# A two-layer decoder trunk: preparation of operands in the opening, and places of the state update, output and norm steps in the schedule

## What was changed

Five things. In the opening, `N_SOON` goes from 3 to 2; the rescaling of F tiles 2 and 3 moves from ahead of the main list into it, and block remainder 5 comes right after the norm products; the odd-numbered `h_rest` subtractions of the first norm move from VectorE to GpSimd; a small Sqrt on ScalarE ahead of the squares is left out, and ScalarE's first two gates no longer wait for the first two F evictions; the squares of the other half (`x_sq`) hang on tiles 1 to 4 and no longer on 8 to 11. In phase IA the norm steps of the second half are listed ahead of the `lev` steps of the same tile. In phase IB the state update `upd` of half 1 moves from index 24 to 22, and `out` from 27 to 25. In phase D0A the steps `r_sum` and `r_spr` of half 1 come one tile earlier.

```diff
--- before.py
+++ after.py
@@ -47,7 +47,7 @@
 GEMM_BANKS = 2
 FIRST_BANKS = (0, 1, 3, 4, 2, 7)
 N_FIRST = 4
-N_SOON = 3
+N_SOON = 2
 EVICT = {"F": "a", "Q": "d", "I": "a", "V": "a", "QA": "a", "K": "a", "G": "d", "O": "a", "U": "d", "D": "d"}
 IB_CUT = 18
 
@@ -115,6 +115,9 @@
     put("IA", 1, "norm_sum", 3, 1)
     for p in range(6):
         put("IA", 1 + p, "post", 3, 1, p)
+    put("IA", 13, "norm_sum", 0, 1)
+    for p in range(5):
+        put("IA", 14 + 2 * p, "pre", 0, 1, p)
     for G in range(GROUPS):
         for g in range(2):
             i = 9 + 4 * G + 2 * g
@@ -125,9 +128,6 @@
     for G in range(GROUPS):
         for g in range(2):
             put("IA", 9 + 4 * G + 2 * g, "lev", 0, G, g)
-    put("IA", 13, "norm_sum", 0, 1)
-    for p in range(5):
-        put("IA", 14 + 2 * p, "pre", 0, 1, p)
     put("IA", 18, "bias_in", 0, 0)
     put("IA", 18, "bias_in", 0, 1)
     put("IA", 25, "state_in", 0)
@@ -192,18 +192,21 @@
         for g in range(2):
             put(*late[10 + 4 * G + 2 * g], "lev", 1, G, g)
     put("OA", 7, "k_t", 1)
+    put("IB", 22, "upd", 1)
     put("IB", 18, "norm_sum", 1, 0)
     put("U0A", 1, "v_store", 1)
     for p in range(6):
         put("IB", 18 + p, "post", 1, 0, p)
-    put("IB", 24, "upd", 1)
-    put("IB", 27, "out", 1)
+    put("IB", 25, "out", 1)
     put("IB", 24, "bias_in", 1, 0)
     put("IB", 24, "bias_in", 1, 1)
     for p in range(5):
         put("IB", 24 + (p + 1) // 2, "pre", 2, 0, p)
     put("IB", 26, "norm_sum", 2, 0)
     put("IB", 25, "k_store", 1)
+    put("D0A", 0, "r_sum", 1)
+    put("D0A", 1, "r_spr", 1, 0)
+    put("D0A", 2, "r_spr", 1, 1)
     put("U0A", 0, "state_out")
     span = [("U0A", i) for i in range(8)] + [("D0A", i) for i in range(8)]
     for u in range(8):
@@ -212,9 +215,6 @@
         put(*span[1 + u], "sc", 1, u)
     put("U0A", 3, "bias_in", 1, 2)
     put("U0A", 5, "bias_in", 1, 3)
-    put("D0A", 1, "r_sum", 1)
-    put("D0A", 2, "r_spr", 1, 0)
-    put("D0A", 3, "r_spr", 1, 1)
     put("D0A", 3, "a_sq", 1)
     put("D0A", 4, "a_sum", 1)
     put("D0A", 6, "a_spr", 1, 0)
@@ -241,6 +241,8 @@
         l = o.l
         if name in ("norm_sum", "post") and which[0] == 3 and which[1] == 1:
             if l == 0:
+                if name == "post" and which[2] < 4:
+                    here.append(("x_sq", 0, 1, which[2]))
                 continue
             l = l - 1
         if which[:2] == [0, 0] and name in ("norm_sum", "pre"):
@@ -254,8 +256,6 @@
         if o.i == 1:
             here.insert(0, ("first_sum", 0))
             here.append(("rel", 0))
-        if 8 <= o.i < 12:
-            here.append(("x_sq", 0, 1, o.i - 8))
         if o.i == 3:
             here.append(("rel_row", 0))
         if o.i == 5:
@@ -754,6 +754,9 @@
 
             for v in range(1, RING):
                 rest(v)
+            for c in range(1, KC, 2):
+                pool.wait_ge(S["h_hi"], c + 1)
+                V.tensor_tensor(hl[0][:, c, :], first_x[:, c, :], hh[0][:, c, :].bitcast(F32), ALU.subtract).then_inc(S["h_odd"], 1)
             table = {"lev": lev, "wide": wide, "s_upd": s_upd, "kc_own": kc_own, "r_spr": r_spr, "a_spr": a_spr}
             for o in outs:
                 steps(o, table)
@@ -816,7 +819,7 @@
                         act.wait_ge(S["nap"], scaled_before(m) + c + 1)
                         A.activation(hh[h][:, c, :], (acc[h] if m else first_x)[:, c, :], ACT.Copy).then_inc(S["h_hi"], 1)
 
-            uses = [(S["ev_a"], outs[0].evn), (S["ev_a"], outs[1].evn)]
+            uses = [None, None]
             gates = [0]
             ups = [0]
 
@@ -1011,7 +1014,6 @@
             for p in range(1, 4):
                 x_high(p)
             high(1)
-            A.activation(rn[:, 0:1], eps[:], ACT.Sqrt)
             for p in range(4):
                 x_sq(0, 0, p)
             high(2)
@@ -1454,6 +1456,8 @@
                                                ALU.mult, ALU.mult).then_inc(S["nap"], 1)
                 if p:
                     for c in (2 * p - 2, 2 * p - 1):
+                        if m == 0 and c % 2:
+                            continue
                         dve.wait_ge(S["h_hi"], 8 * (4 * l + k + h) + c + 1)
                         done = S["h_odd" if c % 2 else "h_even"]
                         if k == 2:
@@ -1481,6 +1485,8 @@
                     dve.wait_ge(S["gate"], n_gate[0])
                     dst = (qq if o.kind == "Q" else gg)[o.h][:, o.k, :]
                     V.tensor_tensor(dst, src, tmp[:, gate_slot[o.n], 0:n], ALU.mult).then_inc(S["ev_d"], 1)
+                elif o.n in (2, 3):
+                    f_scaled(o)
                 elif o.kind == "U":
                     k = n_up[0]
                     if o.k == 0 and o.tile == 0:
@@ -1800,12 +1806,8 @@
                 f_scaled(o)
             for p in range(5):
                 pre(0, 0, 0, p)
-                if p == 1:
-                    rest(RING)
-            for o in outs[2:N_FIRST]:
-                f_scaled(o)
-            rest(RING + 1)
-            rest(RING + 2)
+                if p in (1, 4):
+                    rest(RING + p // 4)
 
             table = {"x_sq": x_sq, "norm_sum": norm_sum, "post": post, "pre": pre, "rel": rel, "q_odd": q_odd, "q_rise": q_rise,
                      "lev": lev, "upd": upd,
```

## What the kernel has to compute

```python
h = rms_norm(x, g_mix_pre)
proj = h @ w_in                    # (T, 1024) x (1024, 3584)
q, f, i, g, qa, ka, va = split(proj)
rec, s_new = hgrn2_mixer(q, f, i, g, lb, g_rec_out, s0)   # f = lb + (1-lb)*sigmoid(z), chunkwise recurrence
attn = rms_norm(attention(qa, ka, va), g_attn_out)        # three dilated windows, relative bias
x = x + rms_norm(concat(rec, attn) @ w_out, g_mix_post)
h = rms_norm(x, g_mlp_pre)
u = square(relu(h @ w_up))         # (1024, 4096)
x = x + rms_norm(u @ w_down, g_mlp_post)
```

## Baseline

| | before |
|---|---|
| median of 3 runs | 1579.48 us (1577.58 to 1581.49) |
| profiled execution | 1577.58 us, span 1575.7 us |
| TensorE busy | 1531.6 us, 97% |
| TensorE weight load busy | 1459.7 us, 93% |
| VectorE busy | 1024.8 us, 65% |
| ScalarE busy | 801.0 us, 51% |
| GpSimd busy | 120.5 us, 8% |
| mean granted TensorE clock | 0.997 |

### Its profile

The page is one execution under the profiler, slowest core; times in us unless marked ns, Lnnn a source line. Parts: engine busy times, 40 slices in busy tenths (PEclk is TensorE's granted clock), DMA queues, the critical chain, the costliest instruction groups (busy, mean ns, idle before and its releaser), DMA issues.

```text
span 1575.7 us, 29819 instructions
## 1 busy us (share of the span) xinstructions
PE 1531.6 (97%) x11984; PEld 1459.7 (93%) x11984; DVE 1024.8 (65%) x1788; ACT 801.0 (51%) x1421; POOL 120.5 (8%) x160
## 2 busy tenths in 40 slices
PE   6999999999999999999899999999999999999996
PEld 6998789998999999999899987899889999999996
DVE  6874768765557656345988557877555775653576
ACT  7446654565445544134664465545645454541442
POOL 2220124000000000000002100420000000000000
PEclk9999999999999999999999999999999999999999
DMA  6644744453454556335543467344435545552443
GB/s 217 202 154 164 262 168 143 152 156 106 134 164 147 184 178 185 96 119 159 150 150 131 153 222 254 116 135 150 152 107 152 158 149 185 187 162 82 145 148 114
DMA packets 83236, 247.88 MB, mean 157 GB/s; under 512 B 8691, under 2 KB 26483, under 8 KB 82972
## 3 DMA queue, kind: packets, MB, share of 16 engines
q1 hardware_dynamic: 83100, 245.98, 49.2%
HBM read 234.13 MB, written 14.44 MB: 158 GB/s over the span
## 4 chain that ended last, share of the span: by engine, by line
PE 81%; DVE 10%; ACT 3%; DMA 3%; issue 2%; SPq 1%; DVEq 0%; ACTq 0%
PE ps L1072 65%; PE ps L1069 6%; DVE w_rest L1398 3%; PE ps L1132 3%; DMA kc<-kcT 2%; DVE reg L1437 1%; PE ps L1269 1%; PE ps L1282 1%; PE ps L1297 1%; ACT w_high L767 1%; DVE x L1441 1%; DMA bias<-rel_scratch 1%; DVE norm_every L1422 1%; DVE square_sum L1411 1%; DVE s_in L1670 0%
## 5 line engine op out<-in xcount | busy, mean ns | idle before, releaser
L1072 PE MATMUL ps<-h_high,w_rest 128*128 128x320 f32 (+1 forms) x1888 | 567.6, 301 | 4.6 <-DVE w_rest L1398 2.4
L1072 PE MATMUL ps<-h_rest,w_high 128*128 128x320 f32 (+1 forms) x1888 | 558.2, 296 | 0.0
L1072 PE MATMUL ps<-h_high,w_high 128*128 128x320 f32 (+1 forms) x1888 | 558.2, 296 | 0.0
L767 ACT ACTIVATE w_high<-w_raw 128x1024 fp32r<-128x1024 f32 x384 | 402.1, 1052 | 222.5 <-PE ps L1072 221.9
L1398 DVE TENSOR_TENSOR w_rest<-w_raw,w_high 128x1024 fp32r<-128x1024 f32 x380 | 471.0, 1244 | 33.9 <-ACT w_high L767 33.8
L1072 PEld LDWEIGHTS ps<-h_high,w_rest 128*128 128x128 f32 x1888 | 358.0, 190 | 19.3 <-issue 14.1
L1072 PEld LDWEIGHTS ps<-h_rest,w_high 128*128 128x128 f32 x1888 | 358.2, 190 | 0.5
L1072 PEld LDWEIGHTS ps<-h_high,w_high 128*128 128x128 f32 x1888 | 358.1, 190 | 0.0
L1072 PE MATMUL ps<-u_high,w_rest 128*128 128x320 f32 (+1 forms) x1024 | 305.5, 298 | 3.8 <-DVE u_rest L1519 2.0
L1072 PE MATMUL ps<-u_high,w_high 128*128 128x320 f32 (+1 forms) x1024 | 303.1, 296 | 0.0
L1072 PE MATMUL ps<-u_rest,w_high 128*128 128x320 f32 (+1 forms) x1024 | 303.1, 296 | 0.0
(11 more groups left out here) (203 smaller groups left out, 1665.4 us busy)
## 6 DMA issues: line engine op xcount, KB each, us to landing
w_raw<-w SPq DMA_DIRECT2D x384, 512.0 KB, 3.6
kc<-kcT SPq DMA_DIRECT2D x16, 512.0 KB, 8.5
vc<-vc SPq DMA_DIRECT2D x16, 512.0 KB, 7.5
s_in<-s SPq DMA_DIRECT2D x8, 512.0 KB, 6.4
ss<-s_in SPq DMA_DIRECT2D x8, 512.0 KB, 5.8
bias<-rel_scratch SPq DMA_DIRECT2D x8, 512.0 KB, 5.4
rel_scratch<-rel_row SPq DMA_DIRECT2D x1, 2560.0 KB, 11.7
bias<-rel_scratch SPq DMA_DIRECT2D x8, 256.0 KB, 5.3
```

The lines of the kernel that those rows point to most:

```text
L767: A.activation(whi[:, v % RING], raw[:, v % RING], ACT.Copy).then_inc(S["w_hi"], 1)
L1072: last = pe.matmul(ps[:, bank, 0:n], wt[:, slot, c, :], xt[:, c, :], **flags)
```

## A guess before measuring

TensorE, busy 1531.6 of 1575.7 us, was taken to set the end nearly everywhere. Opening +1.7 and projection ends -3.6 gave -1.9 us, from 1579.5 to 1577.6; predicted 1577.8, between 1573.9 and 1581.8.

## On the chip

Slower: a run takes 0.54% more time than it did.

The changed kernel takes 1589.32 us (1587.67 to 1590.41, five runs) against 1581.24 us before (1577.58 to 1583.28, five runs): ratio 1.0054, 95% interval 1.0038 to 1.0070. It is slower by 0.5%; 1577.8 us had been forecast. What follows accounts for the pair of profiled executions. They lie further apart than the medians, 1590.21 against 1577.58 us, because the one before is the fastest of its runs; and one execution among the experiments, 2472.85 us long at a granted clock of 0.557, is in no ratio.

A forecast was written before the change was run, and what follows sets the result against it.

The forecast's parts named there:

- The opening ends 1.7 us later.: Opening: third weight remainder near 41.2 us, fourth near 44.5 against 43.03; TensorE's wait grows to some 5 us, ending 1.7 later.
- The slow cadence: After the 5 us opening pause, matmuls begin 0.27 instead of 0.15 us apart; 19 cost 2.3 us; kept outside the sum.
- GpSimd's four subtractions: Opening: four h_rest subtractions (0.4 us each) go to GpSimd, so the second remainder ends near 31.5 instead of 34.4 us.
- the second Q tile 1.3 us earlier: Opening: with the second remainder ready sooner, TensorE gets about 1.3 us back.
- Moving the output and norm steps only reorders work with slack.: Moved output and norm steps: claimed to reorder work with slack only; no time in the sum.
- The update fills the wait and gives 1.8 us per layer.: End of each layer's first input projection: update matmuls fill TensorE's 2.1 us wait, returning 1.8 us per layer, 3.6 together.
- The chance of a loss: Whole kernel: chance of a slower time 0.08, against 0.75 within 0.3% and 0.17 faster by over 0.3%.
- strongest case: Strongest way to a slower end: slow matmuls after the opening pause, and the update fails to fill the wait: 1583.5 us.

## Afterwards

### Why the prediction was wrong: a term that was missing, one mis-sized, and one that came back as another wait

**The main cause of the slower time** is the opening. With N_SOON at 2 and the rescaling of the third F tile in the main list, the third weight remainder stands on VectorE behind the F arithmetic. TensorE pauses for 4.7 us, and comes back at a granted clock of 0.56: 24 matmuls take 5.97 us where they take 3.5 at full clock. With the whole opening put back the kernel took 1581.82 us, ratio 1.0013 to the kernel before where the change has 1.0054, so the opening is about three quarters of the loss. That order alone, set into the kernel before, made a pause of 4.0 us, a clock of 0.53 and 1582.37 us against 1579.14, ratio 1.0018: by itself it accounts for about a third of the loss. In the changed kernel VectorE came to this order 2.1 us later (35.8 instead of 33.7 us), through a later norm and GpSimd's subtractions beside it, and with the squares of the other half in between it took 1.8 us longer; what each of these costs in time was not measured apart. The second cause is the order of the norm and `lev` steps, told below; putting it back gave 0.22%. The two shares add up to more than the loss, which intervals of 0.1 to 0.16% each way allow.

**"The opening ends 1.7 us later."** This step failed by its size. The mechanism, one long pause for the third remainder, was right and the size was not; the fourth Q tile started 8.2 us later (51.27 against 43.08 us). Of the 6.5 us that were missing, 4.1 are that the third remainder, put at 41.2 us, came at 45.3, and 2.4 are the slow tile behind the pause. Between the second weight remainder of the opening and the third the forecast had 9.7 us and the changed kernel 9.5, so the work in between, the squares with it, was judged well. The whole lateness stands ahead: the second one was put at 31.5 us and came at 35.8. Three terms failed, the first two missing from the sum and the third with the wrong sign:
- The slow cadence was priced (2.3 us) but kept out of the sum, as a rival. It was the case: the slow tile cost 2.4 us. The Trainium skill, TensorE: Matmul & The Clock Gate, Part 1, says that the gate has the two levels 1.2 and 2.4 GHz and sets the one by how busy the array has been; the trace agrees, with 1.00 over the tile ahead of the pause and 0.56 over the tile behind it. The longest pause of the kernel before, once running, was 2.1 us; a forecast that more than doubles it should have the slow tile in its sum.
- The Sqrt that was taken out had no term in the sum; the norm was left where it stood. It had loaded ScalarE's table at 12.58 us, while the squares that follow had to wait for VectorE anyway (the last four squares start at 16.6 us in both kernels); without it the load of 1.28 us stands at 20.72 us, ahead of the norm, and the norm's reciprocal starts 1.4 us later (22.58 against 21.18 us). The Trainium skill, ScalarE: Activation LUTs, What ACT_TABLE_LOAD costs, gives about 1283 ns for the load itself; the trace has 1.28 us.
- GpSimd's four subtractions were taken as 1.6 us saved on VectorE. Beside them a pair of VectorE's products took 2.25 instead of 1.01 us, and the second remainder 1.88 instead of 1.21 us. With the four back on VectorE that remainder ended at 34.8 instead of 35.8 us, so handing them over cost 1.0 us and saved nothing. The Trainium skill, SBUF — State Buffer, section "SBUF: two separate sides", says that a VectorE operation with two SBUF inputs and a GpSimd one that reads SBUF exclude each other for their whole length; the longer times agree in direction, and no run here shows the lock itself. The third remainder too came 1.0 us earlier with the four put back, and the time was the same, 1589.13 us: a real effect that did not reach the end.

The forecast also had the second Q tile 1.3 us earlier; it came 2.4 us later. The tile ahead of it waited twice for `h_rest` subtractions, 1.1 and 0.8 us (0.2 and 0.6 us with the four back on VectorE), and twelve of its matmuls ran at a granted clock of 0.50. That did not move the end by itself, as the pause behind it took up the difference. So it was partly luck that the length of the pause came out right (4.7 for some 5 us): it began and ended some 4 us later than forecast.

**"Moving the output and norm steps only reorders work with slack."** This step failed. In the first projection (IA) the norm products of the other half now stand ahead of the `lev` work of the same tile. ScalarE waited 2.44 us for such a product with the `q_mov` copies behind it, and TensorE waited 1.61 us for those copies, in each of two layers. With those steps listed behind again the kernel took 1584.85 us, ratio 1.0032 instead of 1.0054, about 3.5 us. In the MLP the recurrence's norm step (`r_spr`), listed one tile earlier, made TensorE wait 1.15 us in each layer for banks that VectorE had yet to free; that cost 0.2 us where the clock held and 1.8 us in layer 1, where it fell. All engines walk one list in order, so a step listed earlier delays every later step on every engine that it touches, also where TensorE was never idle before.

**"The update fills the wait and gives 1.8 us per layer."** The first half was right: the wait at the first V tile fell from 2.1 to 0.4 us. The gain was not kept. VectorE's share of the update (2.65 us) now stood ahead of the square sums; ScalarE waited for these with its eviction of the last K tile behind them, and TensorE waited 1.3 us for that bank, in each of two layers. The forecast had followed VectorE's update up to the remainder ahead of it and not on to what stood behind it. With the moves in IB and D0A alone the kernel took 1578.9 against 1579.14 us, ratio 0.9997 (0.9987 to 1.0006). The 1.6 us that the traces show for layer 1 are another matter: there the kernel before had a slow tile (16 slow matmuls behind its 2.1 us pause), and the changed one, with the pause cut, has none at that place. It has one later in the same layer, behind a wait of 1.15 us, which took as much away again.

**The chance of a loss** was given as 0.08, with 1583.5 us as its strongest case. That case had the slow tile at its right size (2.3 us, measured 2.4) and the lost gain of the update. It lacked the 4.1 us by which the third remainder came later, and the norm order in the first projection.

What stays open: how much of the time each remaining part of the opening costs, the late norm, the squares moved to tiles 1 to 4 and GpSimd's subtractions. With the order of remainders put back in the changed kernel the fourth Q tile still started at 46.6 us, 3.5 us later than before, behind a pause of 2.2 us, and the time was 1586.23 us. The Sqrt and the squares were not tried by themselves.

### What to carry to other kernels

When TensorE is busy 97% of the time, a schedule change can lose far more than it can win, and a pause has to be charged twice: its length, and the slow matmuls that may follow it (1.5 to 2.9 us here, behind pauses of 1.15 to 5.7 us). When a step is moved in a list that several engines walk, look on each of them for what now stands behind it, most of all for a short copy or eviction that frees a bank or feeds TensorE behind an operation that waits for another engine. A table load is cheap only where its engine would have waited anyway. An operation handed to GpSimd has to be charged for what it does to VectorE's operations beside it.

### What the runs showed of the hardware

A granted clock of about half was found behind pauses far shorter than the 4.7 us one, and not each time. In the changed kernel it followed a wait of 1.15 us in the MLP of layer 1 (0.51 over the next 3.5 us) and not the same wait in layer 0 (1.00), and it stood at 0.50 around two waits of 1.1 and 0.8 us in the opening. With the opening put back it stood at 0.50 from 211.05 to 214.46 us, and the last wait before that, which ended at 209.59 us, was 0.6 us long. In the kernel before, the pause of 2.1 us at the end of the first projection was followed by a full-speed tile in layer 0 and by 16 slow matmuls in layer 1. The two stretches of that one execution:

```profile
303.03:307.68 4.65, 4.65 (x41) 4.65 (x41) 4.41 (x8) 3.33 (x7) 0.00 (x0) 1.00 0.73 196
1076.70:1081.50 4.80, 4.80 (x28) 4.80 (x29) 3.96 (x6) 2.31 (x5) 0.00 (x0) 0.64 0.65 194
```

That is 1.5 us from the same pause. Such tiles, present or absent, may be part of the spread of some 5 us between executions of one kernel; no run here shows how large a part.
